# Weight blocks loaded and split in halves, with additions to x and two weight splits in another order

### What is the reference?

```python
for l in range(2):
    h = rmsnorm(x, norm_mix[l])
    if l == 0:                                # causal pooling mixer, windows 2, 4, 8, 16
        u = h @ pool_w_in                     # 2048 x 2048
        z = grouped(window_means(u) - u, pool_w_group) * pool_scale   # 4 groups of 512 x 512
        x = x + z @ pool_w_out                # 2048 x 2048
    else:                                     # dilated attention over a shared K/V
        k, v = rmsnorm(x, norm_kv) @ w_k_shared, ... @ w_v_shared     # 2048 x 512 each
        x = x + dilated_attention(h @ dil_w_q, k, v) @ dil_w_o        # 2048 x 3072, 1024 x 2048
    hm = rmsnorm(x, norm_mem_q[l])            # cross-attention to 256 memory tokens, 4 heads
    x = x + mem_attention(hm @ mem_w_q[l], mem_k[l], mem_v[l]) @ mem_w_o[l]   # 2048 x 512, 512 x 2048
    hf = rmsnorm(x, norm_ffn[l])              # feed-forward, inner width 5632
    x = x + (silu(hf @ w_gate[l]) * (hf @ w_up[l])) @ w_down[l]
y = rmsnorm(x, norm_final)
```

### What was edited?

Each weight block is loaded by two transfers with a semaphore for each half, split by two instructions on ScalarE and two on VectorE, and waited for by half on TensorE. A slot's first half can be loaded when the first half of its old block has been used, except after the blocks that are used by columns. In the group projection `zF` gets eight places in `xs_flat` instead of two in `tmp`, and ScalarE's wait for `h_ready` goes. In the memory output projections, in the dilated output projections and ahead of the dilated queries the calls of `upto` stand elsewhere relative to `add_x`, `high_tiles` and `low_tiles`. In memory attention two splits on VectorE, and one on ScalarE, go behind the samples' work.

```diff
-        zF = tmp[:, 0:4 * T].rearrange("p (j m t) -> p j m t", j=2, m=2)
+        zF = xs_flat[:, 0:16 * T].rearrange("p (j m t) -> p j m t", j=8, m=2)
...
-        raw_in = [sem(f"raw_in{i}") for i in range(NSPLIT)]
+        raw_in = [[sem(f"raw_in{i}_{half}") for half in range(2)] for i in range(NSPLIT)]
...
+        def half_block(buf, n, half):
+            return buf[:, n % NSPLIT, half * BLK // 2:(half + 1) * BLK // 2]
+
+        def by_columns(n):
+            name = [p for p, nb, _ in PHASES if nb and N0[p] <= n][-1]
+            return name in ("grp", "mo0", "mo1", "f0d2", "f1d2")
...
             def load_block(n):
-                if n >= NSPLIT:
-                    eng.wait_ge(half_used, 2 * (n - NSPLIT + 1))
                 if n == N0["do"] + 2:
                     eng.wait_ge(v_used, VU0["dil"] + 4)
                 src = weight_source(n)
-                eng.dma_start(raw_as(n % NSPLIT, src.shape[1]), src).then_inc(raw_in[n % NSPLIT], 16)
+                nk = src.shape[1]
+                for half in range(2):
+                    if n >= NSPLIT:
+                        eng.wait_ge(half_used, 2 * (n - NSPLIT) + (2 if by_columns(n - NSPLIT) else 1 + half))
+                    ks = slice(half * nk // 2, (half + 1) * nk // 2)
+                    eng.dma_start(raw_as(n % NSPLIT, nk)[:, ks, :], src[:, ks, :]).then_inc(raw_in[n % NSPLIT][half], 16)
...
             def hi(n, more=0):
-                landed(eng, n, more)
-                nc.scalar.activation(whi[:, n % NSPLIT, :], raw[:, n % NSPLIT, :], ACT.Copy).then_inc(hi_ready, 1)
+                for half in range(2):
+                    landed(eng, n, half, more)
+                    nc.scalar.activation(half_block(whi, n, half), half_block(raw, n, half), ACT.Copy).then_inc(hi_ready, 1)
...
             def high_items(gen, l):
+                upto(N0[f"mo{l}"] + 3)
                 for i in range(4):
-                    upto(N0[f"mo{l}"] + min(i + 3, 5))
                     for j in range(2):
                         high_tiles(gen, 4 * i + 2 * j, G0[f"mo{l}"] + 2 * i + j)
+                    if i:
+                        upto(N0[f"mo{l}"] + min(i + 3, 5))
...
                 samples_exp(0)
-                upto(mo + 3)
                 samples_exp(1)
...
-                    eng.wait_ge(h_ready, 8 + (2 * gi - 1 + j if gi else 0))
                     eng.wait_ge(acc_free, g)
                     for m in range(2):
                         c = GAIN["scale"][0] + 4 * gi + 2 * j + m
-                        last = nc.scalar.activation(zF[:, j, m, :], acc[:, 2 * (g % 2) + m, 0:T], ACT.Copy, scale=gains[:, c:c + 1])
+                        last = nc.scalar.activation(zF[:, 2 * gi + j, m, :], acc[:, 2 * (g % 2) + m, 0:T], ACT.Copy, scale=gains[:, c:c + 1])
...
             side_copy(SIDE["kt"], stage)
+            upto(N0["dq"])
             side_copy(SIDE["kt"] + 1, stage2[0:TS, 0:MEMD])
-            upto(N0["dq"] + 1)
             for m in range(0, DC, 2):
...
                 high_tiles("mix1", m)
+                if m == 2:
+                    upto(N0["dq"] + 1)
...
             for j in range(8):
-                upto(N0["do"] + j + 2)
+                upto(N0["do"] + min(j + 3, 9))
                 high_tiles("memq1", 2 * j, G0["do"] + j)
...
-            def block_ready(n, more=0):
-                eng.wait_ge(hi_ready, more + (n + 1))
-                eng.wait_ge(lo_ready, more + (n + 1))
+            def block_ready(n, half, more=0):
+                eng.wait_ge(hi_ready, more * 2 + (2 * n + half + 1))
+                eng.wait_ge(lo_ready, more * 2 + (2 * n + half + 1))
...
                 for i in range(nb):
-                    block_ready(n + i, nmore)
                     for k in range(8):
+                        if k % 4 == 0:
+                            block_ready(n + i, k // 4, nmore)
...
             def lo(n, more=0):
-                eng.wait_ge(hi_ready, more + (n + 1))
-                v.tensor_tensor(wlo[:, n % NSPLIT, :], raw[:, n % NSPLIT, :], whi[:, n % NSPLIT, :].bitcast(F32),
-                                ALU.subtract).then_inc(lo_ready, 1)
+                for half in range(2):
+                    eng.wait_ge(hi_ready, more * 2 + (2 * n + half + 1))
+                    v.tensor_tensor(half_block(wlo, n, half), half_block(raw, n, half), half_block(whi, n, half).bitcast(F32),
+                                    ALU.subtract).then_inc(lo_ready, 1)
...
                 samples_probabilities(0)
-                upto(mo + 2)
                 samples_max(1)
                 head_finish(2)
                 head_turned()
                 samples_turned(0)
                 samples_probabilities(1)
                 head_finish(3)
-                upto(mo + 3)
                 samples_turned(1)
...
                 samples_out(ab[:, 1, TP:TP + P], NH_MEM, 1).then_inc(h_ready, 1)
-                eng.drain()
+                upto(mo + 2)
 
             def mem_layer(l):
                 mem_attention(l)
                 for i in range(4):
-                    upto(N0[f"mo{l}"] + i + 2)
                     for j in range(2):
                         block_used(N0[f"mo{l}"] + i, half=1 + j)
                         add_x(G0[f"mo{l}"] + 2 * i + j, 4 * i + 2 * j)
                         if i + j:
                             low_tiles(f"ffn{l}", 4 * i + 2 * j - 2)
+                        if i == 0 and j == 0:
+                            upto(N0[f"mo{l}"] + 3)
+                        if i == 2 and j == 0:
+                            upto(N0[f"mo{l}"] + 4)
...
                 upto(N0["vsh"] + 2 * j + 3)
                 if j:
-                    upto(N0["dq"] + 1)
+                    upto(N0["dq"])
                     for m in range(0, DC // 2, 2):
                         low_tiles("mix1", m)
+                        if m == 2:
+                            upto(N0["dq"] + 1)
...
             eng.drain()
+            upto(N0["do"] + 2)
             for j in range(8):
-                n = N0["do"] + j
-                upto(n + 2)
-                block_used(n)
+                block_used(N0["do"] + j)
                 add_x(G0["do"] + j, 2 * j)
-                if j < 7:
-                    upto(n + 3)
-                low_tiles("memq1", 2 * j)
+                if j:
+                    low_tiles("memq1", 2 * j - 2)
+                upto(N0["do"] + min(j + 3, 9))
+            low_tiles("memq1", DC - 2)
```

More of the change, by code:

```diff
@@ L370, in cached_landed, with landed @@
             eng.wait_ge(cached_in[CACHED_SLOT[key]], CACHED_LAND[key])
-        def landed(eng, n, more=0):
-            eng.wait_ge(raw_in[n % NSPLIT], more * 4 + 16 * (n // NSPLIT + 1))
+        def landed(eng, n, half, more=0):
+            eng.wait_ge(raw_in[n % NSPLIT][half], more * 4 + 16 * (n // NSPLIT + 1))
+        def half_block(buf, n, half):
[3 more added lines that the diff above has]
+            return name in ("grp", "mo0", "mo1", "f0d2", "f1d2")
         xg = xs_flat[:, 0:DC * T].rearrange("p (m t) -> p m t", m=DC)
@@ L396, in load_block @@
                 src = weight_source(n)
-                eng.dma_start(raw_as(n % NSPLIT, src.shape[1]), src).then_inc(raw_in[n % NSPLIT], 16)
+                nk = src.shape[1]
[4 more added lines that the diff above has]
+                    eng.dma_start(raw_as(n % NSPLIT, nk)[:, ks, :], src[:, ks, :]).then_inc(raw_in[n % NSPLIT][half], 16)
             def loop_blocks(name, turns, per, source):
-                with eng.Fori(0, turns) as i:
+                peeled = 1 if by_columns(N0[name] - 1) else 0
+                for j in range(per * peeled):
+                    load_block(N0[name] + j)
+                with eng.Fori(peeled, turns) as i:
                     for j in range(per):
                         n = N0[name] + j
-                        eng.wait_ge(half_used, 2 * per * i + 2 * (n - NSPLIT + 1))
                         src = source(i, j)
-                        eng.dma_start(raw_as(n % NSPLIT, src.shape[1]), src).then_inc(raw_in[n % NSPLIT], 16)
+                        for half in range(2):
+                            eng.wait_ge(half_used, 2 * per * i + 2 * (n - NSPLIT) + 1 + half)
+                            ks = slice(4 * half, 4 * half + 4)
+                            eng.dma_start(raw_as(n % NSPLIT, 8)[:, ks, :], src[:, ks, :]).then_inc(raw_in[n % NSPLIT][half], 16)
             def cols(w, k0, nk, c):
@@ L806, in quad_item @@
                 for i in range(nb):
-                    block_ready(n + i)
+                    block_ready(n + i, 1)
                     for m in range(4):
@@ L825, in value_phase @@
                 for i in range(4):
-                    block_ready(n + i)
                     s = (n + i) % NSPLIT
                     for k in range(4):
+                        if k % 2 == 0:
+                            block_ready(n + i, k // 2)
                         if ready is not None:
@@ L1466, in _ @@
```

(2 more changed lines are left out.)

### What did one profiled run look like?

The page is one execution under the profiler, slowest core; times in us unless marked ns, Lnnn a source line. Parts: engine busy times, 40 slices in busy tenths (PEclk is TensorE's granted clock), DMA queues, the critical chain, the costliest instruction groups (busy, mean ns, idle before and its releaser), DMA issues.

```text
span 2374.6 us, 44090 instructions
## 1 busy us (share of the span) xinstructions
PE 2319.3 (98%) x19160; PEld 2283.6 (96%) x19160; DVE 1308.8 (55%) x1310; ACT 911.1 (38%) x777; POOL 114.4 (5%) x131
## 2 busy tenths in 40 slices
PE   7999999999999999999999999989999999999998
PEld 6899998999999999999999998889999999999998
DVE  7578555655445554455546764565554455544554
ACT  6433444433333333333444334543333333333333
POOL 0000111100000000000101021120000000000001
PEclk9999999999999999999999999999999999999999
DMA  7565664555555555555556456545555555555553
GB/s 240 195 195 170 222 201 172 165 181 183 179 177 177 177 178 182 185 179 177 178 187 209 152 199 232 178 155 183 177 177 177 180 183 181 180 178 177 177 180 123
DMA packets 376208, 433.22 MB, mean 182 GB/s; under 512 B 7936, under 2 KB 344144, under 8 KB 375582
## 3 DMA queue, kind: packets, MB, share of 16 engines
q1 hardware_dynamic: 365838, 397.50, 51.2%
q0 software_dynamic: 9552, 33.68, 4.0%
q10 hardware_dynamic: 720, 0.58, 0.1%
HBM read 426.21 MB, written 6.45 MB: 182 GB/s over the span
## 4 chain that ended last, share of the span: by engine, by line
PE 88%; issue 4%; DVE 3%; DMA 2%; ACT 2%; POOLq 1%; DVEq 0%; POOL 0%; SPq 0%; ACTq 0%
PE acc L757 28%; PE acc L759 28%; PE acc L758 28%; DVE wlo L1233 1%; POOLq L1835 1%; ACT whi L456 1%; DMA raw<-in_pool_w_out 1%; PE ab L1004 0%; PE acc L835 0%; PE acc L856 0%; DMA raw<-in_dil_w_q 0%; PE acc L836 0%; PE acc L837 0%; DMA raw<-in_mem_w_v 0%; DMA raw<-in_mem_w_k 0%
## 5 line engine op out<-in xcount | busy, mean ns | idle before, releaser
L1233 DVE TENSOR_TENSOR wlo<-raw,whi 128x2048 fp32r<-128x2048 f32 x372 | 851.5, 2291 | 592.4 <-ACT whi L456 571.2
L757 PE MATMUL acc<-xs,whi 128*128 128x264 f32 (+1 forms) x3776 | 1081.6, 286 | 6.8 <-DVE x L1288 3.1
L759 PE MATMUL acc<-xs,wlo 128*128 128x264 f32 (+1 forms) x3776 | 1073.4, 284 | 0.0
L758 PE MATMUL acc<-xs,whi 128*128 128x264 f32 (+1 forms) x3776 | 1072.7, 284 | 0.0
L456 ACT ACTIVATE whi<-raw 128x2048 fp32r<-128x2048 f32 x372 | 710.3, 1912 | 897.6 <-DMA raw<-in_ffn_w_up 327.8
L757 PEld LDWEIGHTS acc<-xs,whi 128*128 128x128 f32 x3776 | 709.9, 188 | 8.3 <-DVE x L1288 3.8
L759 PEld LDWEIGHTS acc<-xs,wlo 128*128 128x128 f32 x3776 | 713.6, 189 | 0.0
L758 PEld LDWEIGHTS acc<-xs,whi 128*128 128x128 f32 x3776 | 711.2, 188 | 0.3
L757 PE MATMUL acc<-hA,whi 128*128 128x264 f32 (+1 forms) x1216 | 347.0, 285 | 6.0 <-ACT tmp L656 2.1
L759 PE MATMUL acc<-hA,wlo 128*128 128x264 f32 (+1 forms) x1216 | 345.7, 284 | 0.0
L758 PE MATMUL acc<-hA,whi 128*128 128x264 f32 (+1 forms) x1216 | 344.9, 284 | 0.0
(11 more groups left out here) (289 smaller groups left out, 1152.1 us busy)
## 6 DMA issues: line engine op xcount, KB each, us to landing
raw<-in_ffn_w_gate SPq DMA_DIRECT2D x88, 1024.0 KB, 5.0
raw<-in_ffn_w_up SPq DMA_DIRECT2D x88, 1024.0 KB, 5.0
raw<-in_ffn_w_down SPq DMA_DIRECT2D x88, 1024.0 KB, 5.3
raw<-in_dil_w_q SPq DMA_DIRECT2D x24, 1024.0 KB, 5.0
raw<-in_pool_w_in SPq DMA_DIRECT2D x16, 1024.0 KB, 5.3
raw<-in_pool_w_out SPq DMA_DIRECT2D x16, 1024.0 KB, 5.4
raw<-in_mem_w_v SPq DMA_DIRECT2D x8, 1024.0 KB, 7.8
raw<-in_mem_w_k SPq DMA_DIRECT2D x8, 1024.0 KB, 5.1
```

What stands on the lines that cost most here:

```text
L757: mm(out, w_hi, hi_, start=first, stop=False)
L758: mm(out, w_hi, lo_, start=False, stop=False)
L759: return mm(out, w_lo, hi_, start=False, stop=last)
L1233: v.tensor_tensor(wlo[:, n % NSPLIT, :], raw[:, n % NSPLIT, :], whi[:, n % NSPLIT, :].bitcast(F32), ALU.subtract).then_inc(lo_ready, 1)
```

### What were the times without the change?

| what | value |
|---|---|
| time, median of 3 runs | 2376.31 us (2375.81 to 2376.61) |
| the profiled execution's own time | 2376.49 us |
| its span in the profile | 2374.6 us |
| TensorE busy (PE) | 2319.3 us, 98% |
| VectorE busy (DVE) | 1308.8 us, 55% |
| ScalarE busy (ACT) | 911.1 us, 38% |
| GpSimd busy (POOL) | 114.4 us, 5% |
| low-part splits (`wlo`, VectorE) | 372, 2291 ns each |
| high-part splits (`whi`, ScalarE) | 372, 1912 ns each |
| weight loads | 1024 KB each, about 5 us to landing |

### What was expected?

The prediction took TensorE to bound the kernel nearly everywhere, with about 55 us of waits in the span. Its terms, 6 + 4.6 + 2 + 1 + 1.5 = 15.1 us off 2376.3, gave 2361 us, range 2356 to 2368.

### Faster or slower?

Faster: a run takes 1.1% less time than it did.

The kernel after takes 2350.49 us (median of 4 runs, 2348.53 to 2351.49) against 2376.06 us before (4 runs, 2374.11 to 2376.61): a ratio of 0.9893, 95% interval 0.9876 to 0.9910, 25.6 us less. The profiled executions span 2374.6 and 2346.4 us, 28.2 us apart; that of the kernel after is the fastest of its four runs, so this pair shows 2.6 us more than the medians.

The account below looks back on a forecast made before the run.

Parts of the forecast that it names:

- the gain can only come from the places where TensorE waits for another engine: Whole kernel: TensorE has no idle time in the feed-forward stretch, so only its about 55 us of waits can shrink.
- The memory attention, forecast at 4.6 us: Fourth head's wait for transposed probabilities: moving the 2.29 us split behind the samples, twice, gives 4.6 us.
- The dilated output projection, forecast at 6 us: Adding the finished tile to x before splitting nearly ends 4.7 us of bank waits and 2.5 us for key copies: 6 us.
- The group projection and the dilated queries: Scale copies' own buffer gives 2 us of a 2.1 us wait; splits brought forward ahead of dilated queries about 1 of 1.7.
- The halves' 1.5 us: At the start and after stalls: half blocks land and split sooner, estimated at 1.5 us.
- The feared way to a slower kernel: Wait in each block's middle breaks TensorE's run: one 0.122 us matmul for 372 blocks, 45 us back, 2407 us; slower 0.03.

### Why was the prediction right in most of its waits and wrong in its sum?

**The main cause.** The kernel got 25.6 us faster (2376.06 to 2350.49 us). In the profiled executions, 28.2 us apart, TensorE waits 17.6 us less (55.3 to 37.7 us idle), because additions to x and copies that free a bank or feed it now stand ahead of weight splits; and the same 19160 matmuls are busy 10.6 us less (2319.3 to 2308.7 us). Of these 10.6 us 8.7 are clock: five times the granted clock had fallen behind waits of 1.6 to 3.2 us, at about 1.7 us each, where it doesn't fall now. The cause of the other 1.9 us stays open.

With TensorE kept at work through its 3.2 us wait in the memory attention by transposes that serve nothing, and nothing else changed, the clock behind the wait was 1.00 and not 0.66, and the 64 products there took 1.93 us and not 3.26 us, though they began at the same moment. Over the eight traces of this case, five of six waits of 2.9 to 3.2 us at this place were followed by slow products, and none of ten waits of at most 0.96 us. That shows the lower clock to come from the idle time. The Trainium skill says in "TensorE: Matmul & The Clock Gate", Part 1, that the array runs at 1.2 GHz after idling and at 2.4 GHz when busy; the trace agrees: between 392 and 394 us of the kernel before, behind the 3.2 us wait, the granted clock was 0.50, the lower level.

A part of this was luck. The clock fell behind a 1.86 us wait in the dilated attention in the kernel before and not in the kernel after; the change leaves this wait as it is, so the 1.7 us there are not shown to be its work.

**The step that failed: "the gain can only come from the places where TensorE waits for another engine".** The prediction summed waits, 15.1 us. The waits fell by 17.6 us, which alone would have given 2358.5 us, inside the range of 2356 to 2368 us. What it had no term for is the busy time behind the waits, 10.6 us in the profiled pair, and this took the time below the range, to 2350.5 us. The granted clock of the kernel before shows it: 0.98 and 0.96 in the two memory stretches (from the statistics ahead of a layer's memory queries to those of its feed-forward network) against 1.00 in the feed-forward one.

**The memory attention, forecast at 4.6 us** (the length of the two splits that stood ahead of the fourth head's transposed probabilities), is where it shows most. The wait itself fell from 6.1 to 1.9 us over both layers, 4.2 us, close to the forecast; the clock behind it gave about 1.7 us more in each layer. With the splits moved alone, where a new wait of 0.8 us in each layer for cached values took back a part, the kernel took 2369.6 us, 6.4 us less.

**The memory output projections had no term of their own.** The prediction gave most of the 4.7 us that TensorE waited for additions to x to the dilated output projection. Only 2.5 us were there; the other 2.2 us were in the two memory output projections, with 0.8 us each of waits for GpSimd's sums. With their new order alone the kernel took 2370.3 us, 5.0 us less. With attention and output together the memory stretches gave 13.9 us where 4.6 had been forecast. About 1.7 of them are the clock behind the key copies that end the dilated output projection; the other 12.2 us are 7.6 above the forecast, more than half of the 13.1 us by which the 28.2 us of the profiled pair exceed the 15.1 forecast.

**The dilated output projection, forecast at 6 us, gave 6.05 us**: from its first matmul to the next statistics it took 60.57 us before and 54.52 us after. The reason held too: with the addition first, additions come every 5.85 us, TensorE's own pace, and not every 7.05 us. What was missing is again the clock: behind its last wait, 2.54 us for the key copies, the clock was 0.61 before, for the 1.7 us that count in the next stretch.

**The group projection and the dilated queries** went as said: the 2.1 us wait for the scale copies is gone, the 1.7 us wait ahead of the queries is 0.3 us. The first statistics after the pooling start 6.0 us earlier, where 2 us for the group and 1.5 us for the halves had been counted; 1.7 of the 6.0 us are clock, and no run takes the rest apart.

**The halves' 1.5 us were an estimate with no row behind it, and came near as the last step only.** They gave 2.4 us on top of the new order (2352.9 us with whole blocks, 2350.5 us with halves), and the intervals of the two, each against the kernel before, overlap. With the old order they gave 13.2 us alone: they shorten chains that the order takes apart too (TensorE idles 48.7 us with halves alone, 38.1 us with the order alone, 37.7 us with both), and about half of that gain in the profiled execution was clock. The new order alone gave 23.1 us.

**The feared way to a slower kernel did not come about.** A wait in the middle of each of 372 blocks was priced at up to 45 us; the first feed-forward stretch took 773.47 us before and 773.35 us after, so it cost nothing there.

What stays open: by the medians the memory output order is worth 5.0 us on the kernel before and 1.5 us within the kernel after, by the stretches 5.4 and 4.0 us; the difference lies within the spread of the runs.

### What carries over to other kernels?

Where TensorE binds, a wait inside a phase can cost more than its length: here waits of 1.6 to 3.2 us were often, not always, followed by a lower clock, for about 1.7 us each time. So compare the busy time of the same matmuls and the granted clock by stretch, not idle time alone, and look at several traces before a change is credited with a clock that rose. Work that another engine does ahead of need belongs behind the step that frees a bank or feeds TensorE next; halves help the same chain by overlap, and gains that shorten one chain must not be added up.

### What did the runs show of the hardware?

- Idle times of 2 to 3 us lowered the granted clock sometimes and sometimes not. With half blocks and the old order, 2.98 us of idle time ahead of the same products left it at 1.00 in layer 0 (64 products in 1.93 us) and at 0.62 in layer 1 (2.64 us). Behind the 2.54 us wait for the key copies it was 0.61 in the kernel before and 1.00 with the attention's splits moved.
- Transposes that serve nothing, put into a 3.2 us wait, kept the clock at 1.00 behind it in both layers.
- GpSimd's addition of 128x528 values took 1.33 us alone and 3.29 us beside VectorE's 2.28 us split of two on-chip inputs. The Trainium skill's "GPSIMD Engine Reference", Specifications, names such VectorE instructions as contending for the interface that both engines share; the trace agrees.
- Splitting a 2048-column instruction in two cost little: the 372 low splits are busy 851.5 us whole and 877.4 us in halves, the high splits 710.3 and 762.0 us, so 0.07 and 0.14 us for a block.
